# A two-block transformer kernel: head put in order of use, token slabs of 512 columns, first memory key slabs ahead of the feed-forward, narrow gate product turned round

## The chip, the cores and the metric

The kernel runs on one core of one Trainium2 chip. The metric is the device time of one execution in microseconds; the median of 3 runs is 1050.96 us (1050.64 to 1051.22).

## What is computed

Two blocks are applied in a row to x, 256 tokens of 1024 features, all in float32. The first block is an mLSTM mixer beside a sparse attention, joined by gates, and a SwiGLU feed-forward. The second block takes the output of the first and a memory of 256 tokens; it has gated linear attention, top-k attention, attention to the memory, and a mixture of 16 experts. Cut to what the change touches:

```
def reference(...):
    x = first_block(x, g_norm_mix, w_in, b_in, ...)
    return second_block(x, mem_2, g_mix_2, g_mem_2, w_in_2, ...)

# in the first block
u = rms_norm(x, g_norm_mix)
proj = u @ w_in + b_in      # columns: mq, mk, mv, mo, mi, mf, nq, nkv, ngate, merge
y_m = mlstm_mixer(mq, mk, mv, mo, mi, mf, ...)
y_n = nsa_mixer(nq, nkv, ngate, ...)
mixed = sum(sigmoid(merge) * (branches @ w_branch))
h = x + mixed @ w_out
f = rms_norm(h, g_norm_ffn)
h = h + (silu(f @ w_gate) * (f @ w_up)) @ w_down
x = rms_norm(h, g_final)
# in the second block
z = rmsnorm(x, g_mix) @ w_in_2                # gq, gk, gv, gg, ga, dq, dk, dv, iq, ik, iw, mq, gates
k, v = split(rmsnorm(mem, g_mem) @ w_mem_kv)  # 2 x 1024 columns
o_mem = softmax(q k^T) v                      # with normed heads; the other branches likewise
```

## The kernel before, in words

Every float32 matrix product is done as three products of a shorter type (fp32r), hi by hi, lo by hi and hi by lo, summed in PSUM (`product`). A tensor X is held as X_hi (rounded) and X_lo = X - X_hi.

**Slabs.** The weights stream through the core in slabs of 1 MB: all 1024 rows (8 groups k of 128 partitions) by SW = 256 columns. `STREAM` lists them in the order of use: qk 4 slabs, nq 2, kv 3, vo 4, merge 8, branch 4, out 4, the feed-forward "ffn" 33, memkv 8, iq 2, mq 4, gqk 4, gvg 8, dkv 2, dq 4, then gates, output and experts. SyncE (SP) issues the load of a slab into a ring of RAW = 4 buffers, slab s as soon as slab s - 4 has been used. ScalarE (ACT) copies the high part (`high`, L560, two halves) into one of HI = 3 buffers, VectorE (DVE) subtracts to get the low part (`low`, L568, two halves), and TensorE (PE) multiplies. The places are written out by hand: after slab j of a stream has been read out, `split_hi` on ACT and `split_lo` on DVE split slab j + 3. All engines work strictly in the order of their programs.

**Two kinds of product.** `slab_rows` holds blocks of the weights stationary and moves the 256 tokens. `slab_tokens` (L614) holds a block of 128 tokens by 128 features stationary and moves the 256 columns of the slab: 2 token tiles t by 8 k by 3 parts = 48 matmuls of 256 columns, tile t into half t of one PSUM bank. Banks 0 and 1 alternate from slab to slab (`BANKED`), and `slab_in` waits until the bank of two slabs ago has been read (`bank_read`). ACT or DVE read the result out, in two pieces of 256 columns. `slab_used` counts the slabs that PE is done with. In the trace a matmul's names are bank<-moving,stationary.

**The head.** x (1 MB) is loaded first, then slab 0, eleven small row loads that land in one tile `rows`, and slabs 1 to 3, all on SP. ACT issues six loads of its own, squares both token tiles of x (`norm_square`, L662) with their sums; DVE makes the mean (L683), GpSimd (POOL) the root (L692), DVE scales x (L687), PE turns the rows tile into columns and then x, 16 transpositions (L701), ACT multiplies by the gain into xT_hi (L708) and DVE makes xT_lo (L715). Slab 0 follows, and the narrow product for the gates (`narrow_product`, L641 on): 32 matmuls with blocks of x stationary and 64 or 32 columns moving. GpSimd loads 2 MB of compression weights (w_cmp) meanwhile.

**From kv to vo.** The last kv slab is read out by DVE (v_sw, L1753), the vo slabs by L1768.

**From out to ffn.** DVE adds each out slab to x (L1967), ACT sums squares of the first 768 columns after slab 2 and of the last 256 after slab 3 (`sums_in_parts`, L670), then mean, root, scale, 16 transpositions, gain and low part as in the head, and the feed-forward begins. The memory is loaded and normed inside the feed-forward, turned and made into memT_hi and memT_lo just before its last product, and the 8 memkv slabs follow the feed-forward.

The functions that the diff touches, as they stand before it:

Of the kernel before, what the change touches and what calls it, by code (L numbers as in the profile page):

```python
# [130 lines left out]
def program(nc, dram, out, plan):  # L131
# [249 lines left out]
    def two(name, shape, dtype=F32):  # L381
# [30 lines left out]
    loads = {n: sem("load_" + n) for n in ("x", "ident", "const", "rows", "rows2", "broadcast", "rel", "small", "cmp", "broadcast2", "rev", "copies", "strip", "twice", "mem", "second",  # L412
# [2547 lines left out]
```

## Time and profile before

| | us |
|---|---|
| median of 3 runs | 1050.96 (1050.64 to 1051.22) |
| the profiled execution, its own time | 1051.17 |
| its span in the trace | 1049.9 |

| engine | busy us | share of the span |
|---|---|---|
| PE (TensorE) | 1021.4 | 97% |
| DVE (VectorE) | 683.2 | 65% |
| ACT (ScalarE) | 587.2 | 56% |
| POOL (GpSimd) | 38.0 | 4% |

203.25 MB are moved in 181677 packets, 194 GB/s over the span. The mean granted clock of TensorE is 0.992 of full speed. A row of the trace has the start in us, the duration in us (of the whole group where it is merged), engine, line, operation, out<-in, count, and in brackets the idle time ahead of it with what ended it. A queue's name with a q (SPq, ACTq) stands for the issue of a transfer. The window rows have the length, then for each engine the busy time with the count of instructions, then the granted clock (1.00 is 2.4 GHz, 0.50 is 1.2 GHz), the busy share of the DMA engines and GB/s.

### The profile page before, as it was taken

Reading aid. Unit: us, or ns where it says so; the run is one execution under the profiler, and the core shown is the slowest. Engines: PE = TensorE matmul, PEld = TensorE weight load, DVE = VectorE, ACT = ScalarE, POOL = GpSimd, SP = SyncE. Lnnn points to the kernel's source line nnn. Section 1 sums busy time; section 2 is a strip of 40 time slices with the busy share of each in tenths; the row PEclk is TensorE's granted clock in tenths of the full one; section 3 lists DMA queues with packets and bytes.
Section 4 is the critical chain, followed back from the end, with each engine's and each line's share of the span. In section 5 each row is a group of like instructions: output and inputs, shape, how many; then the busy total and the mean of one; then the engine's idle time right before and its main releaser. Section 6 shows DMA issues by size and latency. Waiting matters only on the chain.

```text
span 1049.9 us, 17776 instructions
## 1 busy us (share of the span) xinstructions
PE 1021.4 (97%) x7455; PEld 951.0 (91%) x7455; DVE 683.2 (65%) x1018; ACT 587.2 (56%) x880; POOL 38.0 (4%) x49
## 2 busy tenths in 40 slices
PE   5999999989999999999999999999999989999998
PEld 5999988989999999899999979998999978888886
DVE  3865667556555455864575665656555679989992
ACT  4645476645344334653585545675435558777870
POOL 5002000000000000000000001100000000000000
PEclk9999999998999999999999999999999989999999
DMA  9785443456565565555454334553555919999981
GB/s 287 213 264 138 131 151 106 135 174 204 181 199 186 178 198 186 177 172 161 146 157 140 120 122 121 160 167 122 174 188 188 317 57 313 364 358 366 366 316 41
DMA packets 181677, 203.25 MB, mean 194 GB/s; under 512 B 11287, under 2 KB 171646, under 8 KB 181598
## 3 DMA queue, kind: packets, MB, share of 16 engines
q1 hardware_dynamic: 171312, 195.63, 57.8%
q10 hardware_dynamic: 8958, 3.57, 1.5%
q0 software_dynamic: 1328, 2.92, 0.9%
q8 instruction: 59, 0.97, 0.4%
q14 instruction: 20, 0.16, 0.1%
HBM read 200.51 MB, written 2.63 MB: 193 GB/s over the span
## 4 chain that ended last, share of the span: by engine, by line
PE 97%; DVE 1%; DMA 1%; ACT 0%; SPq 0%; issue 0%; POOL 0%; ACTq 0%
PE bank L592 82%; PE bank L701 2%; PE bank L749 1%; PE bank L739 1%; PE bank L2843 1%; PE bank L2910 1%; PE bank L2444 1%; PE bank L2528 1%; DMA rows<-in_pe_cmp 1%; PE bank L2583 1%; PE bank L2545 1%; PE bank L2745 0%; PE bank L2750 0%; PE bank L2883 0%; PE bank L763 0%; PE bank L647 0%
## 5 line engine op out<-in xcount | busy, mean ns | idle before, releaser
L568 DVE TENSOR_TENSOR w_lo<-ring,w_hi 128x1024 fp32r<-128x1024 f32 (+1 forms) x304 | 425.7, 1436 | 186.1 <-ACT w_hi L560 184.8
L560 ACT ACTIVATE w_hi<-ring 128x1024 fp32r<-128x1024 f32 (+1 forms) x304 | 359.5, 1225 | 149.0 <-PE bank L592 101.3
L592 PE MATMUL bank<-xT_hi,w_hi 128*128 128x256 f32 x896 | 255.9, 286 | 0.0
L592 PE MATMUL bank<-xT_hi,w_lo 128*128 128x256 f32 x896 | 252.9, 282 | 0.0
L592 PE MATMUL bank<-xT_lo,w_hi 128*128 128x256 f32 x896 | 252.8, 282 | 0.0
L592 PEld LDWEIGHTS bank<-xT_hi,w_hi 128*128 128x128 f32 x896 | 170.3, 190 | 3.1 <-issue 2.4
L592 PEld LDWEIGHTS bank<-xT_lo,w_hi 128*128 128x128 f32 x896 | 170.4, 190 | 0.6 <-issue 0.2
L592 PEld LDWEIGHTS bank<-xT_hi,w_lo 128*128 128x128 f32 x896 | 170.1, 190 | 0.0
L592 PE MATMUL bank<-w_hi,xT_hi 128*128 128x256 f32 x368 | 104.4, 284 | 0.0
L592 PE MATMUL bank<-w_lo,xT_hi 128*128 128x256 f32 x368 | 102.8, 279 | 0.0
L592 PE MATMUL bank<-w_hi,xT_lo 128*128 128x256 f32 x368 | 102.7, 279 | 0.0
L592 PEld LDWEIGHTS bank<-w_hi,xT_hi 128*128 128x128 f32 x368 | 69.2, 188 | 1.7 <-issue 1.5
L592 PEld LDWEIGHTS bank<-w_lo,xT_hi 128*128 128x128 f32 x368 | 69.2, 188 | 0.0
L592 PEld LDWEIGHTS bank<-w_hi,xT_lo 128*128 128x128 f32 x368 | 69.2, 188 | 0.0
L592 PE MATMUL bank<-w_hi,xgs_hi 128*128 128x512 f32 x128 | 51.5, 402 | 0.0
L592 PE MATMUL bank<-w_hi,xgs_lo 128*128 128x512 f32 x128 | 50.1, 391 | 0.0
L592 PE MATMUL bank<-w_lo,xgs_hi 128*128 128x512 f32 x128 | 49.9, 390 | 0.0
L592 PE MATMUL bank<-w_hi,memT_hi 128*128 128x256 f32 x128 | 36.4, 284 | 1.4 <-DVE x L1988 1.4
L592 PE MATMUL bank<-w_hi,memT_lo 128*128 128x256 f32 x128 | 36.2, 283 | 0.0
L592 PE MATMUL bank<-w_lo,memT_hi 128*128 128x256 f32 x128 | 36.2, 283 | 0.0
L592 PE MATMUL bank<-w_hi,h_lo 128*128 128x512 f32 x88 | 34.4, 391 | 0.0
L592 PE MATMUL bank<-w_lo,h_hi 128*128 128x512 f32 x88 | 34.4, 391 | 0.0
(514 smaller groups left out, 1887.0 us busy)
## 6 DMA issues: line engine op xcount, KB each, us to landing
ring<-in_w_in SPq DMA_DIRECT2D x55, 1024.0 KB, 5.3
ring<-in_w_down SPq DMA_DIRECT2D x31, 1024.0 KB, 7.2
ring<-in_w_gate SPq DMA_DIRECT2D x40, 512.0 KB, 5.6
ring<-in_w_up SPq DMA_DIRECT2D x40, 512.0 KB, 7.3
ring<-in_w_gate SPq DMA_DIRECT2D x11, 1024.0 KB, 5.4
ring<-in_w_up SPq DMA_DIRECT2D x11, 1024.0 KB, 5.4
ring<-in_w_out SPq DMA_DIRECT2D x8, 1024.0 KB, 5.2
ring<-in_w_mem_kv SPq DMA_DIRECT2D x8, 1024.0 KB, 5.8
```

The source lines that it names most:

```text
L560: act.activation(HIGHS[HI_SLOT[s]][:, k, :], RAWS[SLOT[s]][:, k, :], ACT.Copy).then_inc(w_hi_ready, 1)
L568: vec.tensor_tensor(LOWS[SLOT[s]][:, k, :], RAWS[SLOT[s]][:, k, :], HIGHS[HI_SLOT[s]][:, k, :].bitcast(F32), ALU.subtract).then_inc(w_lo_r ...
L592: ins = pe.matmul(dst, a, b, start=(start and j + m == 0), stop=(stop and j == len(pairs) - 1 and m == 2), **kw)
L701: ins = pe.transpose(bank[4 + k // 2][:, at:at + P], src[:, t, k * P:(k + 1) * P], ident[:, :])
L739: ins = pe.matmul(dst, a, b, start=(i == 0), stop=(i == len(parts) - 1))
L749: ins = pe.matmul(dst, a, b, start=(i == 0), stop=(i == len(parts) - 1))
L2444: ins = mm_(bank[3][0:NG * NCMP, j * P:(j + 1) * P], blk[:, j, n, :, :].rearrange("p g c -> p (g c)"), w_cmp1[:, j, n, :], start=(n == 0), ...
L2528: ins = mm_(bank[4 + odd][:, i * K:(i + 1) * K], nqT[odd * ND:(odd + 1) * ND, h // 2, tt * P:(tt + 1) * P], kT[odd * ND:(odd + 1) * ND, br ...
L2545: ins = mm_(dst[odd], v_sw[:, kt, b, g * ND:(g + 1) * ND], aT[:, b, kt, 2 * odd:2 * odd + 2, :], start=False, stop=(b == 1 and kt == tt))
L2583: ins = pe.transpose(nsa_turned(u, kt)[:, i * P:(i + 1) * P], lg_nsa(u)[:, i, kt * P:(kt + 1) * P], ident[:, :])
L2843: ins = mm_(bank[GATHER_BANK[k]][:, :], v[:, t, k * P:(k + 1) * P], onehot[:, t, 0:NGRP, :].rearrange("p g s -> p (g s)"), start=(t == 0 a ...
L2910: ins = mm_(dst, onehotT[:, g, t * P:(t + 1) * P], v[:, 4 * c:4 * c + 4, :], start=(g == 0 and n == 0), stop=(g == NGRP and n == 1), skip_ ...
```

## The change

1. The head. The gain g_mix gets a load and a tile of its own (`rows_mix`, `cols_mix`), ahead of slab 0, which comes in two halves. ACT's table is loaded by an instruction on a ready tile, before x is there. ACT squares token tile 0 and DVE tile 1; DVE scales the first 512 features of each tile and ACT the last 512. The transpositions go to banks 1, 3, 4, 5, 6, 7. Slab 0 is multiplied k by k as xT_lo comes. Small loads move from ACT to SP behind slab 1, five row loads of GpSimd behind the root, b_vo and b_vs behind the first slab, w_cmp behind slab 2.
2. The narrow gate product holds the gate weights (hi and lo, of two k: 128 columns) stationary and moves 256 tokens: 16 matmuls of 256 columns, a copy by ACT, two transpositions.
3. The slabs of vo, memk, memkv, mq, gvg and dq, 28 in all, become "wide": a pair of slabs covers 512 columns, each slab half of the rows (4 of the 8 k). Each has 2 tiles by 4 k by 3 parts = 24 matmuls of 512 columns. The pair fills both banks, tile 0 in one, tile 1 in the other; tile 0 is complete in the middle of the second slab (`wide_pe`), tile 1 at its end. They are read out in pieces of 512 columns. The bytes of a slab stay 1 MB.
4. The first pair of memory key slabs (`memk`) goes between out and ffn. The memory is loaded, squared and scaled earlier, turned after out slab 0, its gain put on ACT after `split_hi` out 0 and its low part on DVE after out slab 2. PE then does: out 1 to 3, memk 0, transpositions of x, memk 1, ffn.

```diff
-              ("branch", "w_branch", 0, 4), ("out", "w_out", 0, 4),
+              ("branch", "w_branch", 0, 4), ("out", "w_out", 0, 4), ("memk", "w_mem_kv_2", 0, 2),
-              ("memkv", "w_mem_kv_2", 0, 8), ("iq", "w_in_2", B_IQ, 2), ("mq", "w_in_2", B_MQ, 4), ("gqk", "w_in_2", B_GQ, 4),
+              ("memkv", "w_mem_kv_2", 2 * SW, 6), ("iq", "w_in_2", B_IQ, 2), ("mq", "w_in_2", B_MQ, 4), ("gqk", "w_in_2", B_GQ, 4),
...
+    WIDE = ("vo", "memk", "memkv", "mq", "gvg", "dq")
+    SECOND = {SLAB[name] + j: j % 2 for name, _, _, n in STREAM if name in WIDE for j in range(n)}
+
+    def wide_weights(name, c, j):
+
+        k = KT // 2 * (j % 2)
+        return weights(name, c + j // 2 * 2 * SW, 2 * SW)[:, k:k + KT // 2, :]
...
+    def tokens_bank(s, t):
+
+        return (BANKED[s] - SECOND[s] + t) % 2
+
+    def tile_read(s, t):
+        return bank_read[tokens_bank(s, t)], 2
...
+    def slab_wide(pe, s, operand, ready=None):
+
+        for t in range(TT):
+            if t and not SECOND[s] and BANKED[s] + 1 >= 2:
+                pe.wait_ge(bank_read[tokens_bank(s, t)], 2 * ((BANKED[s] + 1) // 2))
+            for i in range(KT // 2):
+                k = i + KT // 2 * SECOND[s]
+                if ready and t == 0:
+                    ready(k)
+                if t == 0 and i == KT // 4:
+                    second_half(pe, s)
+                ins = product(pe, bank[tokens_bank(s, t)][:, :],
+                              [([v[:, k, t * P:(t + 1) * P] for v in operand],
+                                [w.rearrange("p (k a) c -> p k (a c)", a=2)[:, i, :] for w in w_parts(s)])],
+                              k == 0, k == KT - 1, skip_group_check=True)
+            if SECOND[s] and t == 0:
+                ins.then_inc(*wide_pe.did(s))
+        return ins
+
+    def tile_out(eng, s, t):
+
+        if t:
+            eng.wait_ge(slab_used, s + 1)
+        else:
+            eng.wait_ge(*wide_pe.done(s))
+        return bank[tokens_bank(s, t)]
...
+        load(rows_mix[:, :], vector_rows(dram["g_norm_mix"][0]), "mix")
+        first = weights("w_in", C_MQ, SW)
+        load(RAWS[0][:, 0:KT // 2, :], first[:, 0:KT // 2, :], "first")
+        sp.dma_start(RAWS[0][:, KT // 2:, :], first[:, KT // 2:, :]).then_inc(slab_loaded[0], 16)
...
+        load_slab(1, weights("w_in", C_MQ + SW, SW))
+        load(small1[:, :, 0:8], weights("w_in", C_MI, 8), "small")
+        load(small1[:, :, 8:32], weights("w_in", C_NGATE, 3 * NH), "small")
+        load(oh_rev[:, :], dram["c_oh_rev"], "rel")
+        load(rel[0:BUCKETS, :], dram["rel_bias"], "rel")
+        load(rel[BUCKETS:BUCKETS + 1, :], dram["c_neg"], "rel")
+        load_slab(2, weights("w_in", C_MQ + 2 * SW, SW))
...
+        act.wait_ge(*setup_pool.done("ones"))
+        act.activation(xn[:, 0, 0:1], ones[:, 0:1], ACT.Square).then_inc(*norm_act.did("table"))
+        act.wait_ge(*norm_act.done("table"))
+        act.wait_ge(loads["x"], 16)
+        act.activation(xn[:, 0, :], x[:, 0, :], ACT.Square, accum_out=ss[:, 0:1])\
+           .then_inc(*norm_act.did("square", "mix", 0))
+        act.wait_ge(loads["first"], 16)
+        act.activation(HIGHS[0][:, 0:KT // 2, :], RAWS[0][:, 0:KT // 2, :], ACT.Copy).then_inc(w_hi_ready, 1)
+        act.wait_ge(*norm_act.done("square", "mix", 0))
+        act.wait_ge(*norm_pool.done("root", "mix"))
+        for t in range(TT):
+            act.activation(xn[:, t, D // 2:], x[:, t, D // 2:], ACT.Copy, scale=ss[:, 2 + t:3 + t])\
+               .then_inc(*norm_act.did("scale", "mix", t))
+        act.wait_ge(*setup_vec.done("cols_mix"))
+        for k in range(KT):
+            if k == KT // 2:
+                act.wait_ge(*loaded(0))
+                act.activation(HIGHS[0][:, k:, :], RAWS[0][:, k:, :], ACT.Copy).then_inc(w_hi_ready, 1)
+                split["hi"] = 1
+            act.wait_ge(*norm_pe.done("turn", "mix", MIX_WITH[k]))
+            act.activation(xT_hi[:, k, :], mix_turned(k), ACT.Copy, scale=cols_mix[:, k:k + 1])\
...
+        act.wait_ge(*in1_pe.done("small_rows"))
+        act.activation(small1_rows[:, :], bank[4][0:2 * NSMALL, 0:T], ACT.Copy).then_inc(*in1_act.did("small_rows"))
...
+        norm_square(act, "mem", mem, (loads["mem"], 16), to=mem_sq)
...
+        split_hi(act, "out", 0)
+        norm_gain(act, "mem", "g_mem", memT_hi)
+        split_hi(act, "out", 1)
...
+            if j == 2:
+                norm_low(vec, "mem", "g_mem", memT_hi, memT_lo)
...
+        split_lo(vec, "memk", 0)
+        split_lo(vec, "memk", 1)
...
+        pe.wait_ge(*norm_vec.done("narrow", "small1"))
+        for k in range(KT):
+            both = small1_parts[:, k:k + 2, :, :].rearrange("p k a n -> p (k a n)")
+            for v in x_parts:
+                ins = mm_(bank[4][:, 0:T], both, v[:, k, :], start=(k == 0 and v is xT_hi),
+                          stop=(k == KT - 1 and v is xT_lo))
+        ins.then_inc(*in1_pe.did("small_rows"))
...
+        turn(pe, "mem", mem, KT, norm_vec.done("scale", "mem", TT - 1), mix_vec.done("n", 3))
         slabs(pe, "out", slab_tokens, (mixT_hi, mixT_lo), 1, 4)
...
+        slabs(pe, "memk", slab_wide, mem_parts, 0, 1, parted(pe, "mem"))
+        pe.wait_ge(*norm_vec.done("low", "mem", KT - 1))
         norm_turn(pe, "ffn")
-        units_pe(pe, "ffn", parted(pe, "ffn"),
-                 lambda: turn(pe, "mem", mem, KT, norm_vec.done("scale", "mem", TT - 1)))
+        slabs(pe, "memk", slab_wide, mem_parts, 1, 2)
+        units_pe(pe, "ffn", parted(pe, "ffn"))
```

**Where the order of the instructions moves.** In the rows below the number in a bank's name is the PSUM bank, w_lo<-ring,w_hi is the low part of half a slab, and "waits" names the semaphores.

ACT at the start of the program, before:

```order
L1133 DMA ident<-in_c_ident 128x128
L1133 DMA small<-in_w_in 128x8x8
L1133 DMA small<-in_w_in 128x8x24
L1133 DMA tri<-in_c_tri 128x128
L1133 DMA mask_after<-in_c_mask_after 128x128
L1133 DMA mask_before<-in_c_mask_before 128x128
L662 ACT_TABLE_LOAD
L662 ACTIVATE xn,ss<-x 128x1024 [waits load_x]
L662 ACTIVATE xn,ss<-x 128x1024
...
L560 ACTIVATE w_hi<-ring 128x1024 [waits slab_loaded0]
L560 ACTIVATE w_hi<-ring 128x1024
L708 ACTIVATE xT_hi<-bank,cols 128x256 [waits norm_pe,setup_vec]
L708 ACTIVATE xT_hi<-bank,cols 128x256 [waits norm_pe] x7
L634 ACTIVATE small_parts<-small 128x8x32 [waits load_small]
```

and now:

```order
L1207 DMA ident<-in_c_ident 128x128
L1211 ACT_TABLE_LOAD
L1211 ACTIVATE xn<-ones 128x1 [waits setup_pool]
L1214 ACTIVATE xn,ss<-x 128x1024 [waits load_x,norm_act]
L1217 ACTIVATE w_hi<-ring 128x1024 [waits load_first]
L1221 ACTIVATE xn<-x,ss 128x512 [waits norm_pool,norm_act]
L1221 ACTIVATE xn<-x,ss 128x512
L1230 ACTIVATE xT_hi<-bank,cols_mix 128x256 [waits norm_pe,setup_vec]
L1230 ACTIVATE xT_hi<-bank,cols_mix 128x256 [waits norm_pe] x3
L1227 ACTIVATE w_hi<-ring 128x1024 [waits slab_loaded0]
L1230 ACTIVATE xT_hi<-bank,cols_mix 128x256 [waits norm_pe] x4
L1233 ACTIVATE small_parts<-small 128x64 [waits load_small]
L681 ACTIVATE small_parts<-small 128x8x32
```

Five of the six loads ahead of the squares are gone from ACT, one square has gone to DVE, and half of the scaling has come in; the high part of slab 0 is split around the gains.

DVE from kv to vo, before (v_sw is the last kv slab's result, v1 the first vo slabs'):

```order
L568 TENSOR_TENSOR w_lo<-ring,w_hi 128x1024 [waits w_hi_ready] x4
L1753 TENSOR_TENSOR v_sw<-bank0,b_vs 128x256 [waits slab_used,load_broadcast2]
L1753 TENSOR_TENSOR v_sw<-bank0,b_vs 128x256
L568 TENSOR_TENSOR w_lo<-ring,w_hi 128x1024 [waits w_hi_ready] x2
L1768 TENSOR_TENSOR v1<-bank1,b_vo 128x2x128 [waits slab_used]
L1768 TENSOR_TENSOR v1<-bank1,b_vo 128x2x128
L568 TENSOR_TENSOR w_lo<-ring,w_hi 128x1024 [waits w_hi_ready] x2
L1768 TENSOR_TENSOR v1<-bank0,b_vo 128x2x128 [waits slab_used]
L1768 TENSOR_TENSOR v1<-bank0,b_vo 128x2x128
```

and now:

```order
L588 TENSOR_TENSOR w_lo<-ring,w_hi 128x1024 [waits w_hi_ready] x4
L1869 TENSOR_TENSOR v_sw<-bank0,b_vs 128x256 [waits slab_used,load_broadcast2]
L1869 TENSOR_TENSOR v_sw<-bank0,b_vs 128x256
L588 TENSOR_TENSOR w_lo<-ring,w_hi 128x1024 [waits w_hi_ready] x4
L1882 TENSOR_TENSOR v1<-bank1,b_vo 128x4x128 [waits wide_pe]
L1882 TENSOR_TENSOR v1<-bank0,b_vo 128x4x128 [waits slab_used]
L588 TENSOR_TENSOR w_lo<-ring,w_hi 128x1024 [waits w_hi_ready] x2
```

The readout of the last kv slab stays behind the splitting of two slabs; the two readouts of the first vo slabs have become one pair of wide ones, with the splitting of two slabs ahead of them.

DVE from out to ffn, before (x<-bank,x adds an out slab):

```order
L1967 TENSOR_TENSOR x<-bank,x 128x256 [waits slab_used]
L1967 TENSOR_TENSOR x<-bank,x 128x256
L1967 TENSOR_TENSOR x<-bank,x 128x256 [waits slab_used]
L1967 TENSOR_TENSOR x<-bank,x 128x256
L678 TENSOR_TENSOR ss<-ss 128x2 [waits norm_act]
L683 TENSOR_SCALAR ss<-ss 128x2 [waits norm_act,norm_vec]
L687 TENSOR_SCALAR xn<-x,ss 128x1024 [waits norm_pool]
L687 TENSOR_SCALAR xn<-x,ss 128x1024
L715 SCALAR_TENSOR_TENSOR xT_lo<-bank,cols,xT_hi 128x256 [waits norm_act] x8
L568 TENSOR_TENSOR w_lo<-ring,w_hi 128x1024 [waits w_hi_ready] x6
L952 TENSOR_TENSOR gated<-gated,bank 128x256 [waits slab_used,ff_silu]
```

and now:

```order
L2082 TENSOR_TENSOR x<-bank,x 128x256 [waits slab_used]
L2082 TENSOR_TENSOR x<-bank,x 128x256
L762 SCALAR_TENSOR_TENSOR memT_lo<-bank,cols,memT_hi 128x256 [waits norm_act] x8
L2082 TENSOR_TENSOR x<-bank,x 128x256 [waits slab_used]
L2082 TENSOR_TENSOR x<-bank,x 128x256
L725 TENSOR_TENSOR ss<-ss 128x2 [waits norm_act]
L730 TENSOR_SCALAR ss<-ss 128x2 [waits norm_act,norm_vec]
L734 TENSOR_SCALAR xn<-x,ss 128x1024 [waits norm_pool]
L734 TENSOR_SCALAR xn<-x,ss 128x1024
L762 SCALAR_TENSOR_TENSOR xT_lo<-bank,cols,xT_hi 128x256 [waits norm_act] x8
L588 TENSOR_TENSOR w_lo<-ring,w_hi 128x1024 [waits w_hi_ready] x10
```

The low part of the memory (memT_lo x8) now stands between the additions of out slabs 2 and 3. The splitting of half slabs, which was x6 behind xT_lo, is x10 behind it, and its first four are those of memk 1 and ffn 0, since PE now has memk 0 and memk 1 around the transpositions.

## Rows read from the trace of the kernel before

**Rows 1.** The page: busy time by engine, and the chain that ended last.

```profile
PE 1021.4 (97%) x7455; PEld 951.0 (91%) x7455; DVE 683.2 (65%) x1018; ACT 587.2 (56%) x880; POOL 38.0 (4%) x49
...
PE 97%; DVE 1%; DMA 1%; ACT 0%; SPq 0%; issue 0%; POOL 0%; ACTq 0%
```

**Rows 2.** The windows view: head, narrow product, slab 1, junction, 512-column product, memkv, mq.

```profile
16.32:22.56 6.24, 6.24 (x49) 6.24 (x49) 4.81 (x9) 3.24 (x6) 1.55 (x3) 1.00 1.04 326
22.56:26.13 3.57, 3.57 (x34) 3.54 (x32) 0.00 (x0) 0.00 (x0) 0.00 (x0) 1.00 1.05 301
26.87:34.27 7.40, 7.40 (x49) 7.27 (x49) 4.34 (x10) 4.64 (x8) 0.00 (x0) 0.77 1.00 300
237.85:241.18 3.33, 3.33 (x17) 3.33 (x17) 1.25 (x4) 3.22 (x8) 0.00 (x0) 0.50 0.10 31
241.20:242.66 1.46, 1.46 (x9) 1.46 (x8) 1.46 (x5) 1.18 (x3) 0.00 (x0) 0.50 0.14 11
264.65:270.13 5.48, 5.48 (x26) 4.51 (x25) 3.11 (x4) 2.01 (x2) 0.00 (x0) 1.00 0.59 191
430.50:453.64 23.14, 23.14 (x192) 23.14 (x193) 16.02 (x21) 12.65 (x21) 1.39 (x2) 1.00 0.61 193
493.26:498.95 5.69, 5.69 (x50) 5.68 (x50) 4.42 (x12) 0.00 (x0) 1.60 (x1) 1.00 0.22 73
```

**Rows 3.** The timeline of the head: SP, ACT, DVE, PE.

```profile
0.75 0.45 SPq L983 DMA_DIRECT2D x<-in_x  x1
6.75 1.28 ACT L662 ACT_TABLE_LOAD   x1 [6.75 <-issue]
8.04 1.06 ACT L662 ACTIVATE xn<-x 128x1024 f32<-128x1024 f32 x1
10.26 0.17 DVE L683 TENSOR_SCALAR ss<-ss 128x2 f32<-128x2 f32 x1 [10.26 <-ACT xn L662]
11.35 1.42 DVE L687 TENSOR_SCALAR xn<-x,ss 128x1024 f32<-128x1024 f32 x2 [0.92 <-POOL ss L692]
12.82 3.68 PE L701 MATMUL bank<-ident,xn 128*128 128x128 f32 x16
34.27 0.27 PE L2392 MATMUL bank<-ident,rows 57*128 57x57 f32 x1
```

**Rows 4.** The timeline from kv to vo: PE, ACT, DVE.

```profile
78.28 0.28 PE L592 MATMUL bank<-w_hi,xT_hi 128*128 128x256 f32 x1
77.02 1.30 ACTq L1207 DMA_DIRECT2D kT<-kT  x2
78.42 2.01 ACT L560 ACTIVATE w_hi<-ring 128x1024 fp32r<-128x1024 f32 x2 [2.86 <-issue]
79.51 2.36 DVE L568 TENSOR_TENSOR w_lo<-ring,w_hi 128x1024 fp32r<-128x1024 f32 x2 [4.49 <-ACT w_hi L560]
81.79 0.75 DVE L1753 TENSOR_TENSOR v_sw<-bank,b_vs 128x256 f32<-128x256 f32 x2
```

**Rows 5.** The timeline from out to ffn: PE and DVE.

```profile
233.16 0.28 PE L592 MATMUL bank<-w_hi,mixT_lo 128*128 128x256 f32 x1
237.85 3.67 PE L701 MATMUL bank<-ident,xn 128*128 128x128 f32 x16 [4.41 <-DVE xn L687]
239.93 3.38 DVE L715 SCALAR_TENSOR_TENSOR xT_lo<-bank,cols,xT_hi 128x256 fp32r<-128x256 f32 x8 [2.14 <-ACT xT_hi L708]
243.23 4.62 DVE L568 TENSOR_TENSOR w_lo<-ring,w_hi 128x1024 fp32r<-128x1024 f32 x4
```

**Rows 6.** DMA issues: count, KB each, median us to landing.

```profile
x<-in_x SPq DMA_DIRECT2D x1, 1024.0 KB, 5.1
ring<-in_w_in SPq DMA_DIRECT2D x55, 1024.0 KB, 5.3
ring<-in_w_mem_kv SPq DMA_DIRECT2D x8, 1024.0 KB, 5.8
```

More of the change, by code:

```diff
@@ L410, in program @@
     ikw = narrow[:, :, GRANK:]
-    loads = {n: sem("load_" + n) for n in ("x", "ident", "const", "rows", "rows2", "broadcast", "rel", "small", "cmp", "broadcast2", "rev", "copies", "strip", "twice", "mem", "second",
+    loads = {n: sem("load_" + n) for n in ("x", "mix", "first", "ident", "const", "rows", "rows2", "broadcast", "rel", "small", "cmp", "broadcast2", "rev", "copies", "strip", "twice", "mem", "second",
                                           "narrow", "router", "g_fin")}
@@ L717, in turned_lo, with mix_turned @@
                .then_inc(*norm_vec.did("low", name, k))
+    MIX_BANK = (1, 3, 4, 5, 6, 6, 7, 7)
+    MIX_WITH = [max(i for i in range(KT) if MIX_BANK[i] == MIX_BANK[k]) for k in range(KT)]
+    def mix_turned(k):
+        at = T if k and MIX_BANK[k] == MIX_BANK[k - 1] else 0
+        return bank[MIX_BANK[k]][:, at:at + T]
     def parted(pe, name):
@@ L1120, in _ @@
                            minus_half[:, 0:TT * MH], ALU.pow).then_inc(*ml_pool.did("root"))
-        for name in ("ffn", "mem", "final", "mix2"):
+        for name in ("mem", "ffn", "final", "mix2"):
             norm_root(pool, name)
@@ L1357, in in_ffn, with tokens_out, mk_out @@
             if e == 2:
-                norm_square(act, "mem", mem, (loads["mem"], 16))
                 narrow_parts_hi(act, "small2", small2, small2_parts, (loads["narrow"], 32))
-        def after_ffn():
-            norm_gain(act, "mem", "g_mem", memT_hi)
-        units_act(act, "ffn", in_ffn, after_ffn)
+        def tokens_out(name, dst, start, end, first=0):
+            for j in range(start, end):
+                s = SLAB[name] + j
+                if SECOND[s]:
+                    for t in range(TT):
+                        src = tile_out(act, s, t)
+                        act.activation(dst[:, t, (j - 1 - first) * SW:(j + 1 - first) * SW], src[:, :], ACT.Copy)\
+                           .then_inc(*tile_read(s, t))
+                split_hi(act, name, j)
+        def mk_out(j):
+            tokens_out("memk", mk, j, j + 1)
+        mk_out(0)
+        mk_out(1)
+        units_act(act, "ffn", in_ffn)
         load(w_a2[:, :], dram["w_gla_a2_2"][0], "second")
@@ L1382, in gqk_out @@
                 split_hi(act, "gqk", j)
-        def tokens_out(name, dst, start, end, first=0):
-            for j in range(start, end):
-                slab_out(act, name, j)
-                for t in range(TT):
-                    act.activation(dst[:, t, (j - first) * SW:(j - first + 1) * SW], half(SLAB[name] + j, t), ACT.Copy)\
-                       .then_inc(*half_read(SLAB[name] + j))
-                split_hi(act, name, j)
         def iq_out(j):
@@ L2710, in _ @@
                in_mem)
-        slabs(pe, "gvg", slab_tokens, x_parts, 5, 6)
+        slabs(pe, "gvg", slab_wide, x_parts, 5, 6)
         pe.wait_ge(*b2_vec.done("ki"))
@@ L2720, in _ @@
             ins.then_inc(*b2_pe.did("att", t))
-        slabs(pe, "gvg", slab_tokens, x_parts, 6, 7)
+        slabs(pe, "gvg", slab_wide, x_parts, 6, 7)
         pe.wait_ge(*b2_act.done("cum", 1))
@@ L2727, in _ @@
             ins.then_inc(*b2_pe.did("ke_tok", t))
[L2728 removed]
+        slabs(pe, "gvg", slab_wide, x_parts, 7, 8)
         pe.wait_ge(*b2_act.done("ke_tok", 1))
```

201 lines of the change are left out of this document (119 added, 82 removed).

## The prediction, made before the changed kernel had run

> **What bounds the kernel now.** The page comes first. TensorE is busy 97% of the span, and the chain of work that ended last is TensorE for 97% of its length [rows 1]; VectorE at 65% and ScalarE at 56% are followed by nobody for long. So the time falls only if TensorE gets less to do, runs at the higher clock where it ran at the lower one, or waits less. The windows view then shows what a piece of work costs it: a slab of 48 matmuls of 256 columns takes 5.69 us in mq and 23.14 / 4 = 5.79 us in memkv, and a product of 24 matmuls of 512 columns, the same multiplications, 5.48 us [rows 2]. The timeline of the head shows TensorE starting on x at 12.82, though x was issued at 0.75 and took 5.1 us to land, that is 5.85 [rows 3, 6]. Last, the timelines from kv to vo and from out to ffn show who is late where the change puts new waits [rows 4, 5].
>
> **The profiled execution.** Its span is 1049.9 us, its own time 1051.17, which is 0.2 above the median of 1050.96. I sum changes of the span and take them off 1051.17, then take 0.2 off for the median.
>
> **Term 1, the head: -6.3 us.** Before, ScalarE issues DMAs until 6.75, loads its table until 8.04, and squares both token tiles one after the other; the mean starts at 10.26 and the scaling at 11.35, 1.09 us later (through GpSimd's root); the scaling takes 1.42 us and the transpositions start at 12.82 [rows 3]. Now the table is there, and the two squares run side by side from x's landing: 5.9 + 1.06 and the read of the sum, about 7.3 to 7.4. Another 1.09 gives 8.5. Each engine scales half of the features, 0.71 us, to which I add 0.25 for ScalarE, which has the high part of slab 0's first half ahead of it. Transpositions start at 9.45, 3.4 us earlier. They then take 3.4 us, 16 at 210 ns as before (12.82 to 16.32). Slab 0 can start no later than its xT_lo comes, k by k; I leave it the 6.24 us of before [rows 2]. Behind it cols now lies in the path, +0.2. The narrow product falls from 3.57 us [rows 2] to 16 matmuls of 256 columns at 118 ns (5.69 / 48) = 1.9, -1.7; two transpositions and ScalarE's copy ahead of them, which the rel product of 0.74 us (26.13 to 26.87) covers for the most part, +0.3. Slab 1 took 7.40 us at a granted clock of 0.77 [rows 2]; ahead of it stood the 3.57 us of narrow matmuls. With columns 256 wide in their place I expect the clock to stay at 2.4 GHz and 5.7 us, -1.7. Sum -3.4 + 0.2 - 1.7 + 0.3 - 1.7 = -6.3: slab 2 starts at about 28.1 instead of behind the row at 34.27. Bounds: if the clock falls in slab 1 all the same and ScalarE's first high part delays its scaling by its 1.0 us, -3.6; if slab 0 overlaps the transpositions' tail, -7.5. Slabs 0 to 3 are not late: the narrow loads stay, and 2 MB of w_cmp, which shared the DMA engines at a share of 1.00 to 1.05 in this stretch [rows 2], now start behind slab 2.
>
> **Term 2, 28 wide slabs: -6.6 us.** For 20 of them (vo, mq, gvg, dq) 5.69 - 5.48 = 0.21 each, 4.2; for the 8 of the memory 5.785 - 5.48 = 0.305 each, 2.4. Both in rows 2. Splitting is the same number of instructions of the same size; the reading out has half as many instructions, twice as long, and lies beside the matmuls. Lower bound: no gain, 0 (a fixed cost per column). Upper: 28 x 0.305 = -8.5.
> The Trainium skill, page "TensorE: Matmul & The Clock Gate", speaks against this term: the start-to-start time of warm matmuls is the columns over 2.4 GHz plus about 2.5 ns. By that rule a wide matmul saves only 2.5 ns per pair, 28 x 24 x 2.5 ns = 1.7 us, and the sum would be 4.9 us higher. The rows measure 118.5 ns and 228 ns, so 9 ns per pair, and the term goes by them.
>
> **Term 3, from kv to vo: +1.5 us.** A wide pair fills both banks, so its tile 1 waits for the bank of the slab ahead after 12 matmuls, 12 x 228 ns = 2.73 us, where the slab before had 5.7 us until the next one. In most places the reading out takes 0.7 us and starts when the slab ends, so it fits. Here it doesn't: vo starts at 78.28, v_sw is read from 81.79 to 82.54, 4.26 us later, since VectorE has w_lo from 79.51 ahead of it, which waits for ScalarE's w_hi at 78.42, which stands behind DMA issues [rows 4]. The order rows show v_sw still behind four w_lo halves. So 4.26 - 2.73 = 1.5 us of waiting. Bounds: 0 if the earlier head lets w_lo get ahead, +4 if one more w_lo pair (2.36 us) is late.
>
> **Term 4, out to ffn: -0.1 us.** Before, TensorE ends out at 233.4, waits 4.41 us for x to be added, summed, rooted and scaled, then does 16 transpositions in 3.33 us and its first matmuls until 242.66, all at half the clock [rows 2, 5]. At full clock the transpositions would be 1.66 and these seven matmuls 0.65 shorter, so the clock costs 2.3 and the junction 6.7 in all. Now memk 0 (5.5 us, work that is only moved) covers the wait for x. But the order rows show the w_lo of memk 1 behind the eight xT_lo on VectorE. With the end of out as 0: memk 0 ends at 5.5, the transpositions at 7.1; gains and xT_lo need some 3.4 us from 6.8 (their row, 239.93, starts 2.1 us after the first transposition) and end at 10.2; one w_lo half, 4.62 / 4 = 1.2, gives 11.4. TensorE waits 7.1 to 11.5, 4.4 us, and by the row of before such a wait is followed by half the clock, 2.3. That is 6.7 again. Bounds: -3 if the clock stays up or xT_lo is faster, +2 if memk 0 waits as well. Behind it w_lo of five slabs, 10 x 1.2 us, keeps ahead of TensorE's 5.5 per slab.
>
> The rest moves work of ScalarE and VectorE that TensorE covers (mem's squares, scale, gain and low part): nothing, while those engines stay at 56 and 65%.
>
> **Sum.** -6.3 - 6.6 + 1.5 - 0.1 = -11.5: own time 1039.7, median 1039.5.
>
> **The rivals.**
> - *The forecast*, all four terms within about 2.5 us of the sum, 1037 to 1042: 0.50.
> - *The junction is really filled*: the w_lo wait is shorter or does not bring the clock down, term 4 is -2.3 to -5. For it speaks that memk 0 is there and that the wait is short of the earlier one only by guesses of mine; against it the order row x10 behind xT_lo x8. 1039.5 - 3.5 = about 1036 (1034.5 to 1037): 0.14.
> - *512 columns cost twice 256*: term 2 is 0. For it: rows 2 give a difference of 4% only, and in another kind of product. Against: the window rows are whole slabs at clock 1.00. 1039.5 + 6.6 = 1046.1: 0.09. The page's rule above has its own time, 1044.4, which lies beside it and within this chance.
> - *More handovers like term 3, or a smaller head*: each pair has 2.73 us of cover, and ScalarE has a w_hi pair of 2.01 us [rows 4] ahead of each readout. One or two waits of 1 us in five places, or the lower bound of the head (+2.7): 1042 to 1045.5: 0.21.
> - *The change does less than it says*: the narrow product of 16 matmuls is followed by a copy and transpositions, and if its 16 stationary blocks waited for VectorE, term 1 would lose 1.7: within the case above.
> - *Slower*: ScalarE, in order, waits for a slab that has not landed while it should read out tile 0. A slab is issued when the one four ahead is used; one slab (5.5 us) later ScalarE comes to its high part, 2.0 us. Tile 0 of a pair is complete 2.73 us after that, and its bank is wanted 2.73 us later still, with 0.6 to read it: 5.5 + 2.73 + 2.1 = 10.3, less 2.0, gives a landing 8.3 us after issue as the point from which it decides; beyond it every us is a us of TensorE in each of the 14 pairs. Transfers land in 5.3 and 5.8 [rows 6], so it needs 2.5 + 0.8 us more in all 14 to reach the time before, as 14 x 0.8 = 11.5: 1051 to 1055, 0.03. For it speaks only the share of the DMA engines in memkv, 0.61 [rows 2].
> - *Within 0.2% (2.1 us, about what a measurement of this kernel can tell from no change) of before*: two of the costs above together, 1049 to 1053: 0.03.
>
> **Range.** Forecast, filled junction and the lower part of the costs: 1034.5 to 1045.5 holds about 0.82 of the chance (0.50 + 0.14 + 0.21, less some of each edge). Faster by over 0.2%: 0.94; within: 0.03; slower: 0.03.
>
> **What would show each step right.** Head: TensorE's transpositions start near 9.45, slab 2 near 28.1, no clock below 1.00 in slab 1. Wide slabs: 24 matmuls in 5.48 us. kv to vo: TensorE idle 1.5 us inside the first vo slab, released by v_sw. Junction: TensorE idle about 4.4 us between the transpositions of x and memk 1, released by w_lo, then half the clock. The prediction is wrong if slab 2 starts after 30, if a wide slab takes 5.6 us or more, if waits of over 0.5 us show at more than three wide pairs, or if the junction has no wait.

## The result, and the profile after

| | us |
|---|---|
| changed kernel, median of 7 runs | 1048.0 (1046.62 to 1050.0) |
| kernel before, 7 runs | 1051.22 (1050.64 to 1052.26) |
| ratio, 95% interval | 0.997 (0.996 to 0.998) |
| profiled execution of the changed kernel, own time, span | 1050.0, 1048.7 |

The change is faster by 0.3%, 3.2 us, where 11.5 us were forecast; 1048.0 lies above the stated range. The windows view of the changed kernel, to be laid beside rows 2: slab 2, the two first vo slabs, the transpositions of x with the wait behind them, memk 1, a pair of memkv, a mq slab, a pair of gvg, a gate slab of the second block, and the last part, from the output product to the end of the experts.

```profile
27.54:33.32 5.78, 5.78 (x50) 5.78 (x49) 5.04 (x9) 4.08 (x8) 0.00 (x0) 1.00 0.76 241
71.70:87.01 15.31, 12.99 (x50) 10.05 (x49) 9.47 (x9) 9.75 (x15) 4.74 (x4) 0.89 0.58 171
238.65:244.63 5.98, 1.91 (x17) 1.67 (x15) 4.41 (x10) 3.48 (x10) 0.00 (x0) 1.00 0.87 208
244.63:251.82 7.19, 7.19 (x25) 5.81 (x26) 5.62 (x5) 2.40 (x3) 0.00 (x0) 0.76 0.34 98
463.87:474.85 10.98, 10.98 (x52) 9.10 (x50) 9.59 (x13) 6.61 (x13) 0.00 (x0) 1.00 0.58 186
489.70:495.36 5.66, 5.66 (x26) 4.48 (x26) 4.42 (x12) 0.00 (x0) 1.60 (x1) 1.00 0.20 76
563.24:574.52 11.28, 11.28 (x51) 9.08 (x49) 6.04 (x6) 5.54 (x8) 0.00 (x0) 1.00 0.57 186
754.72:760.40 5.68, 5.68 (x50) 5.68 (x49) 3.88 (x6) 2.01 (x2) 0.00 (x0) 1.00 0.55 185
811.85:1043.23 231.38, 225.32 (x1133) 190.08 (x1131) 185.15 (x198) 156.19 (x161) 1.11 (x1) 0.97 0.81 277
```

What the reader is to see. Slab 2 starts at 27.54, where before it came behind the row at 34.27 [rows 3]: the head gave more than was forecast. A pair of memkv takes 10.98 us, 5.49 a slab, where it took 5.79: the forecast gain. But the mq slab takes 5.66 us where it took 5.69, and the pair of gvg 11.28, 5.64 a slab: the wide slabs that multiply xT gained next to nothing. (The same two gvg slabs took 11.29 us in the kernel before, from 566.84 to 578.13.) The first two vo slabs take 15.31 us at a mean clock of 0.89; before they took 11.20 (78.28, [rows 4], to the next work at 89.48). And in the last part, which the change does not touch, this execution ran at 0.97 of the clock for 231.38 us; the kernel before:

```profile
815.69:1044.39 228.70, 222.61 (x1134) 188.15 (x1132) 185.40 (x198) 155.74 (x161) 1.11 (x1) 0.99 0.82 281
```

So 2.7 us of the profiled execution are the clock's, in a part that is the same in both. The seven executions of the changed kernel spread over 3.4 us; the two slowest, the profiled one among them, ran at a mean clock of 0.990, the other five at 0.993, and 0.003 of 1048 us is 3.1.

The timeline of the changed kernel at four places, TensorE unless VectorE is named: the transpositions of the head, vo with v_sw, the junction, and the last product of the feed-forward.

```profile
9.12 0.47 PE L2515 MATMUL bank<-ident,xn 128*128 128x128 f32 x1 [2.38 <-DVE xn L1758]
...
73.89 2.36 DVE L588 TENSOR_TENSOR w_lo<-ring,w_hi 128x1024 fp32r<-128x1024 f32 x2 [4.54 <-ACT w_hi L580]
76.17 0.75 DVE L1869 TENSOR_TENSOR v_sw<-bank,b_vs 128x256 f32<-128x256 f32 x2
76.97 0.50 PE L612 MATMUL bank<-w_hi,xT_hi 128*128 128x512 f32 x1 [2.32 <-DVE v_sw L1869]
...
240.22 3.23 DVE L762 SCALAR_TENSOR_TENSOR xT_lo<-bank,cols,xT_hi 128x256 fp32r<-128x256 f32 x8 [2.50 <-ACT xT_hi L755]
243.36 3.49 DVE L588 TENSOR_TENSOR w_lo<-ring,w_hi 128x1024 fp32r<-128x1024 f32 x3
244.63 0.79 PE L612 MATMUL bank<-w_hi,memT_hi 128*128 128x512 f32 x1 [4.07 <-DVE w_lo L588]
...
431.91 0.43 DVE L1014 CAST h_hi<-gated 128x512 fp32r<-128x512 f32 x1 [2.04 <-PE bank L612]
432.37 0.69 DVE L1016 TENSOR_TENSOR h_lo<-gated,h_hi 128x512 fp32r<-128x512 f32 x1
433.16 0.47 PE L612 MATMUL bank<-w_hi,h_hi 128*128 128x512 f32 x1 [1.36 <-issue]
```

The releasers name what was forecast at two places, v_sw and the w_lo of memk 1. The last row was not in the forecast. Its releaser reads "issue", but the two VectorE rows above it fill the idle time from 431.80 to 433.16: TensorE waits for h_lo. In the kernel before, the same two rows stand at 422.02 and 422.49, and TensorE was doing the 16 transpositions of the memory from 421.76 to 423.42:

```profile
421.76 1.91 PE L701 MATMUL bank<-ident,mem 128*128 128x128 f32 x16
...
422.02 0.43 DVE L957 CAST h_hi<-gated 128x512 fp32r<-128x512 f32 x1 [1.97 <-PE bank L592]
422.49 0.69 DVE L959 TENSOR_TENSOR h_lo<-gated,h_hi 128x512 fp32r<-128x512 f32 x1
```

Taking the transpositions away there uncovered a wait of 1.36 us.

**The account**, by the start of the same work before and after: slab 2 at 34.47 and 27.54, -6.9; first vo slab at 78.28 and 71.70, -6.6 (0.3 lost in the kv slabs); behind the second vo slab 89.48 and 87.01, -2.5; the iq slabs, behind memkv, 478.41 and 474.85, -3.6; output product 815.69 and 811.85, -3.8; last experts' part 1044.39 and 1043.23, -1.2. From -2.5 to -3.6 lie the memory slabs (-2.4), the junction (-0.8), the uncovered wait (+1.4) and 0.6 in the first out slab, where TensorE waits for mixT_lo at 212.78.

### The profile page after: what moved, and what is told of

It is laid out like the page before. It is cut to its first block, busy times and chain, and to the rows that moved or that the text cites. A ratio compares the mean times of both kernels' runs of the same rounds, so it can differ in the third digit from the quotient of the medians.

```text
span 1048.7 us, 16418 instructions
## 1 busy us (share of the span) xinstructions
PE 1020.1 (97%) x6770; PEld 916.4 (87%) x6770; DVE 682.9 (65%) x1017; ACT 587.6 (56%) x859; POOL 36.6 (3%) x49
## 4 chain that ended last, share of the span: by engine, by line
PE 92%; DVE 3%; DMA 2%; ACT 2%; issue 1%; ACTq 0%; POOL 0%; SPq 0%; DVEq 0%; POOLq 0%
PE bank L612 78%; PE bank L804 1%; PE bank L794 1%; DMA ring<-in_w_in 1%; PE bank L748 1%; PE bank L2987 1%; PE bank L3054 1%; ACT w_hi L580 1%; DVE w_lo L588 1%; PE bank L2585 1%; PE bank L2669 1%; DMA ring<-in_w_out 1%; PE bank L2724 1%; PE bank L2686 1%; DMA x<-in_x 1%
## 5 line engine op out<-in xcount | busy, mean ns | idle before, releaser
L612 PE MATMUL bank<-w_hi,xT_hi 128*128 128x512 f32 (+1 forms) x208 | 78.8, 379 | 2.4 <-DVE v_sw L1869 2.3
L612 PE MATMUL bank<-w_hi,xT_lo 128*128 128x512 f32 (+1 forms) x208 | 77.2, 371 | 0.0
L612 PE MATMUL bank<-w_lo,xT_hi 128*128 128x512 f32 (+1 forms) x208 | 77.2, 371 | 0.0
L612 PEld LDWEIGHTS bank<-w_hi,xT_hi 128*128 128x128 f32 x208 | 39.5, 190 | 11.5 <-DVE v_sw L1869 2.7
L612 PEld LDWEIGHTS bank<-w_hi,xT_lo 128*128 128x128 f32 x208 | 39.3, 189 | 7.4
L612 PEld LDWEIGHTS bank<-w_lo,xT_hi 128*128 128x128 f32 x208 | 39.5, 190 | 6.7
L612 PE MATMUL bank<-w_hi,h_hi 128*128 128x512 f32 x88 | 34.4, 391 | 1.4 <-issue 1.4
L612 PE MATMUL bank<-w_hi,memT_hi 128*128 128x512 f32 x64 | 26.0, 407 | 5.5 <-DVE w_lo L588 4.1
L612 PE MATMUL bank<-w_hi,turned_lo 128*128 128x512 f32 x80 | 31.1, 389 | 0.0
```

What stands on the lines that cost most here:

```text
L612: ins = pe.matmul(dst, a, b, start=(start and j + m == 0), stop=(stop and j == len(pairs) - 1 and m == 2), **kw)
```

## The experiments

Each was timed beside the kernel before on the same chip. The medians of the kernel before there were 1050.82, 1050.76 and 1051.44, so times are compared through the ratio too.

### Where the operands lie

The trace's start times give the mean distance from one matmul to the next of the same kind (those under 300 ns). In the changed kernel it is 233.3 ns with xT stationary and 512 columns moving (441 of them), and 227.4 with memT stationary; both hold blocks of 128 by 128 and move 512 columns of a weight slab. What differs is the place: in a partition xT_hi begins at byte 39168, a multiple of 128, the weight slabs at 55584, 32 past one, and memT at 149792, also 32 past one. Two kernels pad differently:

```diff
+    sb("pad_xT", [P, 8])                 # e2 only
     xT_hi = sb("xT_hi", [P, KT, T], F32R)
...
     ss = sb("ss", [P, 4 * TT])
+    sb("pad_ss", [P, 8])                 # e1 and e2
```

> The changed kernel with 32 bytes of padding ahead of xT_hi and 32 more behind ss. Before this, xT_hi and xT_lo begin at a multiple of 64 bytes in a partition and the weight slabs (w_hi, w_lo) at 32 past one, as memT and h do. In the trace of the changed kernel matmuls of 512 columns start every 227 ns with memT or h stationary and every 234 with xT; of 256 columns every 120 with memT or the other tensors at 32 and every 117 with xT. Theory A (what counts is whether both operands of a matmul lie at the same offset modulo 64): xT wide matmuls go from 234 to 227 ns, xT matmuls of 256 columns from 117 to 120. The 20 wide xT slabs gain 20 x 24 x 7 ns = 3.4 us, the some 60 narrow xT slabs lose 60 x 48 x 1.6 = 4.6, so the time is 0 to 2 us above the changed kernel, about 1049. Theory B (the tensors differ in something else, their contents or where the weights are read beside them): nothing moves, 1048.

> The changed kernel with 32 bytes of padding behind ss alone: xT stays where it is, and the weight slabs and nearly everything placed behind them move to multiples of 64 bytes. Theory A (equal offset of both operands): the same as with xT moved, wide xT matmuls 227 ns, narrow xT ones 120, memT unchanged at 227, about 1049 us. A variant of it (only the offset of xT itself counts, a multiple of 64 being slow for 512 columns and fast for 256): xT stays at 234 and 117, and memT and h, now at multiples of 64 too, go to 234; the time rises by 8 x 24 x 7 + 11 x 24 x 7 ns = 3.2 us, to 1051. Theory B: nothing moves.

Measured: xT moved 1042.38 us (ratio 0.9919, 0.990 to 0.9938), the weights moved 1043.48 (0.9926, 0.9909 to 0.9942). The wide xT matmuls go from 233.3 to 229.2 ns in both, so the distance between the operands counts, and not where xT is by itself; the variant falls. But the forecast had the narrow ones wrong in sign: with xT moving and 256 columns they went from 119.1 to 117.0 and 117.1, over 2643 matmuls, 5.3 us. The 117 that the forecast set out from was the usual distance (the median), not the mean. The wide ones add 4.1 ns x 441 = 1.8 us. That is why the time fell by 5 us where a small loss was expected; part of the 7.1 went to the clock, whose mean was 0.989 to 0.990 in the executions of both padded kernels and 0.990 to 0.993 in the changed one. The changed kernel with the weights moved, same two stretches as above:

```profile
560.50:571.59 11.09, 11.09 (x52) 9.10 (x51) 6.03 (x6) 5.54 (x8) 0.00 (x0) 1.00 0.58 189
749.75:755.20 5.45, 5.45 (x50) 5.45 (x49) 3.87 (x6) 2.01 (x2) 0.00 (x0) 1.00 0.60 193
```

The gvg pair takes 11.09 instead of 11.28, the gate slab 5.45 instead of 5.68. Both kernels have the operands 64 bytes apart modulo 128. The third offset:

```diff
     ss = sb("ss", [P, 4 * TT])
+    sb("pad_ss", [P, 24])
```

> The changed kernel with 96 bytes behind ss, so that xT and the weight slabs lie at the same offset modulo 128. The runs so far: offset between the two operands 32 bytes (modulo 128): xT wide 234 ns, narrow 117; offset 64 (both padded kernels): wide 229, narrow 113 to 118; offset 0 (memT, h, o_m): wide 227, narrow 120. Theory C (the offset modulo 128 decides): xT wide 227 and narrow 120; wide gains 1 us against the kernel with 32 bytes, narrow loses 60 x 48 x 2 to 6 ns = 6 to 9 us: 1049 to 1052. Theory D (modulo 64 decides, and tensors differ otherwise): as with 32 bytes, 1043.5.

Measured 1051.65 us (1.0006, 0.9994 to 1.0018), as theory C had it in sum. The narrow matmuls are at 120.1 ns. The wide ones at 232.5, not the 227 of memT: this part of theory C falls.

```profile
564.74:575.97 11.23, 11.23 (x51) 9.13 (x50) 6.03 (x6) 5.54 (x8) 0.00 (x0) 1.00 0.58 187
756.35:762.05 5.70, 5.70 (x51) 5.70 (x50) 3.87 (x6) 2.01 (x2) 0.00 (x0) 1.00 0.56 184
```

Does the gain need the change at all? The kernel before, with the padding of 32 bytes behind ss alone:

> The kernel before with one edit: 32 bytes of padding behind ss, so that xT and the weight slabs lie 64 instead of 32 bytes apart modulo 128. If the gain of the padded kernels belongs to the placement and not to the change: its 2642 matmuls that move xT go from 120.0 to about 117 ns (2.9 ns as between the changed kernel and its padded form, less the slow-clock part), 5 to 7.7 us; the 1087 with xT stationary and 256 columns moving stay within 1 ns: 1043.5 to 1046. Rival (it needs the wide slabs): no more than 2 us, 1049.

Measured 1046.52 us (0.9953, 0.9936 to 0.9971). Its 2642 matmuls that move xT went from 120.0 to 116.9 ns (at full clock alone from 119.2 to 116.7), the 1087 with xT stationary from 118.2 to 118.4. Eight floats of padding gave the kernel before 4.9 us, more than the whole change did.

And do other tensors follow? The three edits together (below) and one pad more:

```diff
     w_hi = sb("w_hi", [P, HI, KT, SW], F32R)
+    sb("pad_w", [P, 16])
```

> The three edits together (1031.5) and 64 bytes of padding behind w_hi, so that the other multiplied tensors (ysT, mixT, o_m, o_g, o_d, merged, memT, h) also lie 64 bytes from the weight slabs modulo 128 instead of at the same offset. If the offset decides for any tensor: their 1130 matmuls of 256 columns go from 120 to 117 ns, -3.4 us, and the 430 wide ones of memT and h from 227 to 229, +0.9: 1029.0. Rival (xT differs otherwise, its neighbours or its place in memory): nothing moves, 1031.5.

Measured 1033.09 us (0.9823, 0.9805 to 0.984), against 1031.47 (0.9818, 0.9802 to 0.9834) without it: no difference that counts (the two profiled executions, both at a mean clock of 0.993, took 1032.81 and 1033.37), but not for the rival's reason. Most narrow matmuls fell as expected or more (o_m 120.7 to 118.7, o_g 120.1 to 118.2, merged 120.8 to 115.4; mixT stayed at 120.1), while the wide ones rose by 6 ns (memT 227.2 to 233.3, h 226.7 to 233.1, the experts' turned 226.7 to 231.6), three times what was expected. The offset moves nearly every tensor, and in these the two widths want different offsets. But the distance is not all: xT and the slabs lie in the same places in both kernels, and yet the narrow matmuls of xT went from 117.1 to 116.1, those of the first four ffn slabs from 117.8 to 113.4. What set that isn't known. One product of the feed-forward with h stationary, without the pad and with it:

```profile
279.81:285.25 5.44, 5.44 (x27) 4.51 (x25) 3.11 (x4) 2.01 (x2) 0.00 (x0) 1.00 0.59 193
```

```profile
278.78:284.38 5.60, 5.60 (x27) 4.51 (x26) 3.11 (x4) 2.01 (x2) 0.00 (x0) 1.00 0.55 187
```

### The wide xT slabs taken back

```diff
-    WIDE = ("vo", "memk", "memkv", "mq", "gvg", "dq")
+    WIDE = ("memk", "memkv")
...
-        slabs(pe, "vo", slab_wide, x_parts, 0, 1)
+        slabs(pe, "vo", slab_tokens, x_parts, 0, 1)
```

and so for the other slabs of vo, mq, gvg and dq, with their readout as before.

> The changed kernel with the 20 slabs of vo, mq, gvg and dq as before (48 matmuls of 256 columns, loads of 256 columns); the 8 memory slabs stay wide. Theory (at the offset of 32 bytes between xT and the weights the wide xT slabs gain nothing, and they bring the wait for v_sw and the clock's fall): the matmuls cost the same, the 4.0 us from kv to vo are gone, 1044. Rival (the wide slabs do gain, hidden under something else): the 4.0 come back as slower slabs, 1048.

Measured 1043.26 us (0.9936, 0.9919 to 0.9953). The theory holds: without the 20 wide xT slabs the changed kernel is 4.7 us faster by the medians, 3.6 by the ratios. The two vo slabs:

```profile
71.00:82.47 11.47, 11.47 (x100) 11.47 (x99) 6.17 (x9) 8.97 (x15) 3.00 (x4) 1.00 1.01 248
```

That is kv's end and both vo slabs at full clock and without a gap.

### The wait for v_sw

```diff
-        split_lo(vec, "kv", 1)
         vec.wait_ge(loads["broadcast2"], 16 * 3)
...
                 .then_inc(*half_read(s))
+        split_lo(vec, "kv", 1)
         split_lo(vec, "kv", 2)
```

> The changed kernel with VectorE reading out the last kv slab (v_sw) before it splits the first vo slabs' second w_lo pair, instead of after. Theory 1 (TensorE's wait of 2.32 us inside the first vo slab, from 74.66 to 76.97, is for the bank that v_sw holds): v_sw is read at about 72.5, the wait is gone, and so is the half clock behind it (77.4 to 80.8, 1.7 us); time down by 4.0 us from the changed kernel, to about 1044. Rival (the late slabs are the cause, the loads of vo landing 7 to 12 us after issue): the wait only moves to w_lo of the second vo slab, gain under 1 us.

Measured 1044.37 us (0.9941, 0.9924 to 0.9957), 3.6 less than the changed kernel; theory 1 holds. The vo slabs take what they took before, at full clock:

```profile
71.82:83.02 11.20, 11.20 (x50) 9.01 (x49) 7.43 (x7) 9.65 (x15) 3.38 (x3) 1.00 0.89 240
```

### The wait for memk 1

```diff
                    .then_inc(*norm_act.did("square" if part else "squared", name, t))
+            if part == 0 and name == "ffn":
+                split_hi(act, slab, 2)
...
                 norm_low(vec, "mem", "g_mem", memT_hi, memT_lo)
+                split_lo(vec, "out", 2)
```

> The changed kernel with the splitting of the second memory key slab pulled forward: ScalarE's w_hi between its two parts of the sums of squares (it is idle from 230.3 to 234.2), VectorE's w_lo behind memT_lo, instead of behind xT_lo. Theory 1 (the 4.07 us of idle at 240.56 and the half clock until 248.07 come from that order alone): both are gone, 5.8 us less, about 1042. Rival (the splitting delays the addition of the last out slab and with it x, its root and scale, by 1 to 2.4 us, past the end of memk 0): 1 to 2 us of wait come back ahead of the transpositions, 1044 to 1045.

Measured 1043.53 us (0.9933, 0.9916 to 0.9949), 4.5 less where 5.8 was expected. The junction has no gap left and memk 1 takes 5.54 instead of 7.19 us:

```profile
239.59:245.13 5.54, 5.54 (x28) 4.59 (x26) 5.54 (x11) 3.62 (x8) 0.00 (x0) 1.00 1.12 265
```

The rival did not come: VectorE's addition of the last out slab was not late enough to matter.

### The narrow product as before

```diff
-        for k in range(KT):
-            both = small1_parts[:, k:k + 2, :, :].rearrange("p k a n -> p (k a n)")
...
+        narrow_product(pe, "small1", bank[4][:, T:T + TT * 2 * NSMALL], small1_parts[:, 0:KT, :, :], x_parts, NSMALL)\
+            .then_inc(*in1_pe.did("small"))
```

> The changed kernel with the narrow gate product as before: 32 matmuls of 64 and 32 columns, no copy by ScalarE and no two transpositions. Theory (narrow matmuls ahead of slab 1 bring the granted clock down in slab 1): product 3.6 instead of 2.1 us, transpositions away, slab 1 7.4 us at a clock of 0.77, slab 2 starts at about 30.7 instead of 27.5; 1051. Rival (the clock fell before because of the phase in which it is judged, or of the DMA load): slab 1 stays at 5.9 us, slab 2 at 29.0, 1049.4.

Measured 1049.32 us (0.9992, 0.9983 to 1.0002). The clock fell again behind the narrow matmuls, and slab 2 started at 30.12, 2.6 us later than in the changed kernel. The narrow product with the row ahead of it, and slab 1:

```profile
18.15:21.82 3.67, 3.67 (x36) 3.64 (x34) 3.31 (x5) 1.82 (x3) 1.64 (x3) 1.00 1.11 344
22.61:29.93 7.32, 7.32 (x50) 7.18 (x49) 5.74 (x11) 4.65 (x8) 0.00 (x0) 0.78 0.82 268
```

The whole lost 1.3 us in the median; the rest lies within the spread that the clock makes from one execution to the next. The load of the DMA engines, the second half of the rival, does not explain it: their busy share was 0.82 in this slab 1, and 1.09 in one at full clock below. But the clock does not fall behind the narrow matmuls every time. The kernel before with 32 bytes of padding has them too, and its slab 1 ran at full clock:

```profile
27.18:32.84 5.66, 5.66 (x49) 5.53 (x48) 2.91 (x6) 2.51 (x4) 0.00 (x0) 1.00 1.09 326
```

The clock fell in slab 1 in two of the three profiles with the narrow matmuls and in none of the nine with the turned product. That fits the theory, but when the clock is judged, the first half of the rival, is not ruled out. In that padded kernel slab 2 started at 34.23 all the same, against 34.47: ScalarE's high part of slab 2 waited for its load until 28.77, VectorE came late behind it, and TensorE waited 0.70 us for VectorE at 33.61. There the full clock alone brought slab 2 forward by 0.2 us; the changed kernel also moves other loads behind slab 2.

### The edits together

v_sw first, memk 1 early, and 32 bytes behind ss.

> The changed kernel with three edits together: v_sw read first (alone 3.6 us below the changed kernel), the second memory key slab split early (alone 4.5 us below), and 32 bytes behind ss (alone 4.5 us below). If they are independent: 1048.0 - 12.6 = 1035.4. If the two waits share the fall of the clock, or the faster matmuls leave VectorE and ScalarE behind at some place, one of them gives back 2 to 4 us: 1037 to 1039.

Measured 1031.47 us (0.9818, 0.9802 to 0.9834), 4 us better than the sum of the three. The three were measured against the changed kernel's median, whose executions carry a varying stretch of slow clock, so the surplus isn't settled. The mean clock of the executions is large enough for it: 0.989 to 0.990 with the padding alone, 0.992 to 0.995 with each of the other two edits, 0.990 to 0.993 in the changed kernel, but 0.997 in three of the four with all three edits, and 0.004 of 1048 us is 4 us. This is the best version: 19 us below the kernel before, of which the change as it stood gave 3. It keeps the uncovered wait of 1.36 us at the end of the feed-forward, and has a new one of 1.25 us at 83.82, ahead of the compression product; neither was tried.

## Why the prediction was wrong, point by point

- *Term 1, the head, -6.3: right, somewhat small.* 6.9 measured. The transpositions start at 9.12 (9.45), the narrow product takes 2.08 us (18.38 to 20.46), slab 1 5.87 us at full clock. That the turned product keeps the clock up is likely and not shown: the clock fell in two of three profiles without it and in none of nine with it. Nor was the -1.7 for the clock a term that stands alone, as slab 2 at 34.23 behind a slab 1 at full clock shows; it came out beside the moved loads, and no run separates the two.
- *Term 2, -6.6: this step failed.* "For 20 of them 5.69 - 5.48 = 0.21 each" took the price of a wide matmul from rows with h stationary and applied it to xT. For the 8 memory slabs the price held (5.49 for 5.48). For the 20 xT slabs it did not: mq went from 5.69 to 5.66, a pair of gvg from 11.29 to 11.28, and over the 16 in the second block the account has 0.3 us (-3.6 to -3.8), where 4.2 stood for all 20. It is the sign of being wrong that the prediction names, "if a wide slab takes 5.6 us or more". The nearest row was there: the kernel before has matmuls of 512 columns with an xT operand in its expert part, the 22 that move xT at full clock at 233.3 ns and the 30 that hold it at 233.4; by 237 - 233.4 ns the 20 slabs would have been put at 1.7 us. I chose by width where I should have chosen by operand. The rival "512 columns cost twice 256", at 0.09, was true of these 20.
- *The rule of the Trainium skill*, "TensorE: Matmul & The Clock Gate", "Back-to-back issue gap", which gives columns over 2.4 GHz plus 2.5 ns for an isolated matmul at the higher clock: its 1.7 us for the whole term lies nearer to the measured 2.7 than my 6.6, but by luck. It gives the 8 memory slabs 0.5 us, where they gained 2.4, and the 20 of xT 1.2, where they gained about 0.3. Nor does any offset give its spacings: 256 columns took 115 to 121 ns in the mean where the rule says 109, 512 took 227 to 234 where it says 216. The traces do not agree with it for this kernel.
- *Term 3, from kv to vo, +1.5: right place, too small.* The wait was 2.32 us, because vo started 1 us before the w_hi that VectorE waits for instead of beside it; and 1.7 us of half clock followed, which the term left out though term 4 counts it for a similar wait. 4.1 us in all; the v_sw run gave 3.6 back.
- *Term 4, the junction, -0.1: right in mechanism.* A wait of 4.07 (4.4), then 1.7 (2.3) of slow clock; -0.8.
- *A move costed at nothing.* The memory's transpositions were put down as only moved. Where they stood they covered VectorE's 1.16 us on h: +1.36 (read from the two traces; no run puts them back). Another 0.6 was lost in the first out slab. "What hides behind this?" has to be asked of what leaves a place too.
- *The range.* It held the cases one at a time. Two of them, at 0.09 and 0.21, came together, with a third cost that was not on the list. Two costs together stood outside the range, at 0.03 and 1049 to 1053; 1048.0 lies between the two.

The sum of the errors: +3.9 (term 2), +2.6 (term 3), +1.4 and +0.6 (the move), +0.3 (kv), less 0.6 (head) and 0.7 (junction): 7.5 of the 8.3 us between -11.5 and -3.2. The rest is the clock in the last part, and the spread of the runs.

## What to carry to other kernels

Take the price of a matmul from rows with the same operands in the same places, not only of the same width; and before any restructuring, shift one tensor by 32 or 64 bytes and time it. When a buffer pair replaces alternating buffers, look for the readout with the most work ahead of it in its engine's program and put it first: here one moved line was worth 3.6 us. Splitting one slab earlier, at another place, was worth 4.5. For every piece of work that moves, ask what it was hiding where it stood.

## What the runs showed of the hardware

The distance between matmuls (fp32r, mean ns, clock at full) depends on where the two operands begin in the partition, relative to each other. Worked out from the traces' start times:

| operand pair, columns | offset 32 | offset 64 | offset 0 (modulo 128) |
|---|---|---|---|
| xT moving, weights stationary, 256 | 119.1 | 117.0 to 117.1 | 120.1 |
| weights moving, xT stationary, 512 | 233.3 | 229.2 | 232.5 |
| weights moving, memT stationary, 512 | | 233.3 | 227.2 to 227.6 |
| o_m moving, weights stationary, 256 | | 118.7 | 120.6 to 120.7 |

Offset 64 is best for both rows of 256 columns, but not for all such matmuls: with xT stationary they took 118.2 ns at 32 and 118.4 at 64 (the kernel before and its padded form), with mixT stationary 120.1 at 0 and at 64. For 512 the table contradicts itself, xT and memT wanting different offsets, so the offset modulo 128 isn't the whole rule. What in the memory or the engine makes it so, and whether a larger modulus or the distance to other tensors explains the rest, stays open. A layout that serves each width with its own offset was not tried.

The granted clock follows neither from one wait nor from the narrow matmuls alone; for the latter see the row of slab 1 at full clock above. In the run with memk 1 early TensorE waited 2.22 us for v_sw, and the stretch was at full clock; in the changed kernel 2.32 us at the same place were followed by half the clock. The row of the former, to be laid beside 71.70:87.01 above:

```profile
72.78:86.46 13.68, 11.46 (x51) 8.93 (x50) 9.65 (x9) 9.65 (x15) 6.64 (x4) 1.00 0.67 191
```

And the last part of the program, with the same waits in it, had a clock of 0.97 over 231.38 us in one execution and 0.99 over 228.77 in that of the v_sw run. A difference of under 3 us in a single profile of this kernel can be that alone.
